# Transposing the merged attention heads with a DMA instead of TensorE and VectorE

## The edit

For every latent tile but the last, the sync engine issues a DMA transpose from `m_bf` to `mT` (both in SBUF), once both halves of the merged heads are written and the output projection of the tile before has read `mT`. The output projection waits for this DMA. The 8 transposes on TensorE, their PSUM bank in the rotation, their piece in the pacing (16 pieces become 15) and the copy on VectorE are left out for these tiles. The last tile, whose merge falls in the feed-forward stage, is treated as before. VectorE overwrites `m_bf` only after the DMA of the tile before has landed. In the queue of the sync engine the new DMA stands ahead of the transpose of the normed input in the same iteration.

```diff
@@ _bank_turns
-        if 0 <= m < NT:
-            uses += [("mT", m)]
@@ sp_program
+            def transpose_m(m):
+                sp.wait_ge(s_mA, m + 1)
+                sp.wait_ge(s_mB, m + 1)
+                sp.wait_ge(s_OP, 2 * m)
+                e.dma_start_transpose(out=mT[:], in_=m_bf[:]).then_inc(d_mT, 16)
...
                 if NX - 2 <= it < NX + 2:
                     load_xin(it - NX + 2)
+                if 0 <= m < NT - 1:
+                    transpose_m(m)
                 if 2 * PT <= it + 2 < NX:
                     transpose_xn(it + 2)
@@ pe_program
             def merge_transposes(m):
-                bank, before = banks.take(("mT", m), s_emT, m + 1)
+                bank, before = banks.take(("mT", m), s_emT, 1)
...
             def out_projection(m, h):
                 bank, before = banks.take(("out", m, h), s_x, 2 * m + h + 1)
-                pe.wait_ge(s_emT, m + 1)
+                if m < NT - 1:
+                    pe.wait_ge(d_mT, 16 * (m + 1))
+                else:
+                    pe.wait_ge(s_emT, 1)
...
-                return 16 + 2 * (it % 2 and (it + 1) // 2 < PT)
+                return 15 + 2 * (it % 2 and (it + 1) // 2 < PT)
...
-                if 0 <= m < NT:
-                    merge_transposes(m)
-                yield
@@ dve_program
             def merge_half(n, g):
-                dve.wait_ge(s_mTp, n)
+                dve.wait_ge(d_mT, 16 * n)
...
             def take_mT(m):
                 src = banks6[TURN["mT", m]]
                 dve.wait_ge(s_OP, 2 * m)
-                dve.on(e.tensor_copy(mT[:].rearrange("p k t -> p (k t)"), bf(src)), s_mTp, m + 1).then_inc(s_emT, 1)
+                dve.on(e.tensor_copy(mT[:].rearrange("p k t -> p (k t)"), bf(src)), s_mTp, 1).then_inc(s_emT, 1)
...
-                if 0 <= m < NT:
-                    take_mT(m)
                 if x < NX:
                     rope_add(x)
```

More of the change, by code:

```diff
@@ L438, in build @@
         d_xn2T = sem("d_xn2T")
-        d_xnT = sem("d_xnT")
+        d_xnT, d_mT = sem("d_xnT"), sem("d_mT")
         d_wg = [sem("d_wg%d" % g) for g in range(NG)]
```

## What the kernel has to compute

```python
h = _modulate(_rms_norm(x, norm1_g[l]), sh1, sc1)
q_a, k_a, v_a, q_b, k_b, v_b = _in_proj(h, w_in[l])           # 1024 -> 2304 columns
...
o_a = _window_gqa_latent(q_a, k_a, v_a, k_ac, v_ac, sink_a[l]) # 8 heads of 64
o_b = _neighbourhood_latent(q_b, k_b, v_b, k_bc, v_bc, rpb_b[l]) # 8 heads of 64
x_new = x + g1 * _merge(o_a, o_b, on_a[l], on_b[l], w_out[l])
h2 = _modulate(_rms_norm(x_new, norm2_g[l]), sh2, sc2)
x_new = x_new + g2 * _swiglu(h2, w_gate[l], w_up[l], w_down[l])

def _merge(o_a, o_b, g_a, g_b, w_out):
    return jnp.concatenate([_rms_norm(o_a, g_a), _rms_norm(o_b, g_b)], axis=-1) @ w_out
```

## Baseline

| | us |
|---|---|
| median of 3 timed runs | 1802.8 (1802.47 to 1803.15) |
| the profiled execution, its own time | 1801.61 |
| its span in the profile, slowest core | 1800.1 (cores 1788.0 to 1800.1) |

### One profiled run, no edit

How to read it: one execution, slowest core, us unless ns; L and a number is a source line. 1 busy time by engine, 2 the same in 40 slices (tenths; PEclk the granted TensorE clock), 3 DMA queues, 4 the chain that set the end, 5 groups by cost and what they waited for, 6 DMA issues and landing times.

```text
span 1800.1 us, 30373 instructions; the slowest of 8 cores (1788.0 to 1800.1 us)
## 1 busy us (share of the span) xinstructions
PE 1654.7 (92%) x11929; PEld 811.4 (45%) x12138; DVE 885.1 (49%) x1531; ACT 824.1 (46%) x1402; POOL 53.3 (3%) x70
## 2 busy tenths in 40 slices
PE   5887888989999998986799999999999999999998
PEld 2443444445544444444344444444444444444444
DVE  1377888888777777766233222232222322223212
ACT  2467888888888888776320221202213022030110
POOL 0110000000000000010100000000000000000000
PEclk9998999999999999998899999999999999999999
DMA  9864335443254222178841203122031220310101
GB/s 276 296 163 122 107 128 145 133 133 105 80 122 127 81 85 73 66 146 161 153 104 70 82 13 117 43 75 82 13 117 41 65 94 12 117 42 29 71 1 70
DMA packets 113534, 178.31 MB, mean 99 GB/s; under 512 B 58225, under 2 KB 75249, under 8 KB 113394
## 3 DMA queue, kind: packets, MB, share of 16 engines
q1 hardware_dynamic: 96562, 156.64, 27.5%
q0 software_dynamic: 16832, 19.73, 7.8%
HBM read 149.40 MB, written 33.55 MB: 102 GB/s over the span
## 4 chain that ended last, share of the span: by engine, by line
PE 58%; DVE 17%; ACT 10%; issue 8%; DMA 7%; SPq 1%; DVEq 0%; ACTq 0%
PE p_po L1015 17%; PE p_pss L987 17%; PE p_pss L993 16%; ACT t_P L1227 4%; DVE t_P L1336 3%; PE p_fb L825 2%; DVE t_qk_bf L1304 2%; PE p_fb L780 2%; DMA t_stage<-w_mod 1%; DMA xs_scratch<-t_xres 1%; DVE t_xnT L1270 1%; PE p_po L932 1%; DVE t_T L1286 1%; ACT t_sq L1078 1%; PE p_pss L734 1%
## 5 line engine op out<-in xcount | busy, mean ns | idle before, releaser
L1240 ACT ACTIVATE t_sg<-p_pss 128x512 f32<-128x512 f32 x176 | 105.1, 597 | 692.2 <-PE p_pss L987 678.7
L1227 ACT ACTIVATE t_P<-p_pss 128x1024 bf16<-128x1024 f32 x378 | 375.7, 1015 | 80.7 <-PE p_pss L905 61.6
L1589 DVE TENSOR_TENSOR t_actT<-p_pss,t_sg 128x512 bf16<-128x512 f32 x176 | 121.7, 691 | 454.8 <-PE p_pss L993 376.0
L987 PE MATMUL p_pss<-t_xn2T,t_wg 128*128 128x512 bf16 x1378 | 331.5, 381 | 13.8 <-ACT t_sg L1240 12.2
L993 PE MATMUL p_pss<-t_xn2T,t_wu 128*128 128x512 bf16 x1380 | 330.4, 380 | 1.5
L1015 PE MATMUL p_po<-t_wd,t_actT 128*128 128x512 bf16 x1380 | 303.7, 379 | 1.5
L780 PE MATMUL p_fb<-t_w_in_bf,t_xnT 128*128 128x512 bf16 (+1 forms) x1084 | 247.7, 360 | 17.0 <-DVE t_xnT L1270 6.4
L987 PEld LDWEIGHTS p_pss<-t_xn2T,t_wg 128*128 128x128 bf16 x1408 | 137.5, 98 | 178.7 <-ACT t_sg L1240 12.7
L993 PEld LDWEIGHTS p_pss<-t_xn2T,t_wu 128*128 128x128 bf16 x1408 | 137.6, 98 | 166.9 <-issue 0.8
L1015 PEld LDWEIGHTS p_po<-t_wd,t_actT 128*128 128x128 bf16 x1408 | 137.6, 98 | 166.3
L1603 DVE TENSOR_TENSOR t_tmp<-p_po,t_g_bc 128x512 f32<-128x512 f32 x64 | 44.3, 692 | 219.0 <-PE p_po L1015 219.0
(11 more groups left out here) (160 smaller groups left out, 1405.0 us busy)
## 6 DMA issues: line engine op xcount, KB each, us to landing
t_stage<-w_mod SPq DMA_DIRECT2D x24, 1024.0 KB, 10.2
t_xt<-x SPq DMA_DIRECT2D x32, 512.0 KB, 4.9
t_xres<-x SPq DMA_DIRECT2D x32, 512.0 KB, 3.4
xs_scratch<-t_xres SPq DMA_DIRECT2D x32, 512.0 KB, 3.7
t_xin<-xs_scratch SPq DMA_DIRECT2D x32, 512.0 KB, 4.5
t_xrs<-xs_scratch SPq DMA_DIRECT2D x32, 512.0 KB, 3.5
out<-t_xrs SPq DMA_DIRECT2D x32, 512.0 KB, 2.6
t_wf<-w_in SPq DMA_DIRECT2D x8, 640.0 KB, 16.2
```

The lines of the kernel that those rows point to most:

```text
L987: mm = e.matmul(pg[J % 2], wg[g][:, k, jj * 128:(jj + 1) * 128], xn2T[blk % 2][:, k, :], start=(k == 0), stop=(k == 7))
L1227: act.on(e.activation(P[:, G % RP, :], pss[G % 2][:], AF.Exp), s_S, G + 1).then_inc(s_P, 1)
L1240: act.on(e.activation(sg[:], pg[J % 2], AF.Silu), s_pg, J + 1).then_inc(s_sg, 1)
L1589: dve.on(e.tensor_tensor(actT[:, j, :], pu[J % 2], sg[:], ALU.mult), s_pu, J + 1).then_inc(s_hid, 1)
```

## Expected

The prediction saw no saturated engine in the 32 attention iterations, TensorE, VectorE and ScalarE handing one chain to each other. It took 31 x 0.5 us = 15.5 us from 1802.8, giving 1787 us, between 1778 and 1800.

## Measured

Slower: a run takes 1.7% more time than it did.

| | before | after |
|---|---|---|
| median of the timed runs, us | 1802.47 | 1835.15 |
| ratio to before, 95% interval | | 1.0169 (1.0151 to 1.0187) |
| profiled execution: its own time / span, us | 1801.61 / 1800.1 | 1833.16 / 1831.6 |
| TensorE matmul busy, us | 1654.7 | 1661.6 |
| VectorE busy, us | 885.1 | 873.7 |

The kernel became slower by 1.7%. In some runs (one of the changed kernel's five, at 1919.63 us) four of the cores show a lower granted clock and take longer; the medians here are of all runs and the ratios leave such runs out, so a ratio is not exactly the quotient of two medians.

What follows compares the result with a forecast made beforehand.

Steps and rivals of the forecast that it cites:

- The landing time: Each tile's new DMA transpose: lands in a median of 2.7 us, near 616.8, before the output projection would want it near 618.4.
- 1.6 us of slack: Merged heads to output projection: margin between the transpose's landing near 616.8 and the projection's want near 618.4.
- The prediction's strongest counter-case: Landings at the slowest seen, 5.7 us: TensorE stands still some 1.3 us a tile, near 1828 us; chance of slower 0.14.
- Some chunks shift by a slot, a short wait, a part of the gain: Pacing with one piece less: some projection chunks shift a slot, perhaps costing ScalarE a short wait; no size given.
- 31 times 0.5 us, because the copy and the transposes lie on the chain: Attention tiles: removing 0.61 us of transposes and 0.68 us of copy, overlapping and counted once, saves 15.5 us in all.

## Looking back

### Why the prediction was wrong

The prediction was 1787 us, faster; measured were 1835.15 us, 1.7% slower.

**The main cause.** In tiles 27 and 28 of the 31 the DMA transpose was issued while the packets of GpSimd's loads of the feed-forward weights took 96.8% of the DMA engines' time. It then landed after 18.0 and 13.3 us in place of 2.7, and TensorE, which works in order, waited 15.9 and 12.2 us for it; these two iterations are 24.2 us longer than before, of a loss of 31.5 us in the span of the slowest core. With the last five tiles transposed by TensorE again the ratio to the kernel before fell from 1.0169 to 1.0046. With the weight loads held back instead, the same two tiles took 18.1 and 18.2 us, and waits of 9.3 and 14.1 us appeared in the two tiles during which the loads then ran. The second cause is the pacing: with 15 pieces in place of 16, the second half of a projection chunk comes one attention slot later on TensorE, ScalarE waits 1.26 us for it in each iteration, and each tile takes 0.41 us more. The kernel before, with nothing changed but 15 pieces in place of 16, has the same 23.9 us of waits between 300 and 750 us and is slower by 0.32% (0.19 to 0.44).

**The landing time: right for 29 tiles, wrong for the two that matter.** The prediction took 2.7 us from the DMA transposes of the normed input, with 5.7 us as the worst, and found 1.6 us of slack for every tile. In the ordinary iterations that held: median 2.7 us, and of 29.2 us of waiting only 1.2 outside tiles 27 and 28 (28.0 us in two waits there). But the last of those reference transposes had been issued at 728 us, and in the kernel before the weight loads begin at 777 us. The sample held no transpose under the load that the new ones would meet, so its maximum was no bound. The trace of the kernel before had the hint: loads of 1024 KB on GpSimd's queue with a median of 35.3 us to landing, a peak in the DMA row where attention ends, and, from 790 to 830 us, the sync engine's own loads of `xres` landing after 9.9 us in place of 3.4.

**The prediction's strongest counter-case: right in direction, wrong in shape.** It let every landing be 5.7 us and charged 0.8 us a tile, near 1828 us. The measured time lies near that number by accident: no ordinary tile made TensorE wait more than 0.7 us on the slowest core or 1.0 us on any, and in two it waited 12 to 16 us.

**"Some chunks shift by a slot, a short wait, a part of the gain": the term was mis-sized.** The prediction saw the shift of the projection chunks but gave it no number. It is 1.26 us of ScalarE's waiting in an iteration and more than the whole gain: with 16 pieces and all the DMA transposes, tiles 18 and 19 took 44.94 us, with 15 pieces 46.29, and before the change 45.47. The kernel before, given 15 pieces, lost 8.2 us over tiles 3 to 26, where the changed kernel lost 8.9. Each engine paces its own list of pieces over the same slots; ScalarE's list was not changed, so its copy of the chunk kept its slot while TensorE's second half of the chunk moved to the next. The shift also removed a wait, that for the following chunk (10.4 us in that stretch with 16 pieces), but that one was 0.5 us each time.

**"31 times 0.5 us, because the copy and the transposes lie on the chain": the term was mis-sized.** The prediction counted 0.5 us a tile, 15.5 us in all, and worked out no reason for just that size. With 16 pieces in both kernels the removal is worth 0.53 us in tiles 18 and 19, 0.27 us a tile, and less over a longer stretch: tiles 3 to 26 took 544.45 us in place of 548.32, 0.16 us a tile. With 15 pieces in both, tiles 18 and 19 took 46.28 and 46.29 us: nothing. The waits suggest where it went; no run isolates it. With 16 pieces and no TensorE transposes, from 300 to 750 us, TensorE has a new wait for ScalarE's exponential, and a smaller one for the division:

```profile
PEld p_po L939 <- DVE t_o_sb L1356: 7.3, 16, 0.5
...
PE p_pss L920 <- ACT t_P L1234: 5.2, 19, 0.3
```

The wait of TensorE's weight loads for the division (the first line) was 12.3 us in the kernel before and is 7.3 here, so the copy had been partly on the path; the new 5.2 us for the exponential did not exist. A reading that fits is that the transposes had been done while ScalarE computed exponentials, and that TensorE now reaches the next scores too early. A chain that passes through an instruction does not say that the whole of it can be taken out: 0.68 us of copy and 0.61 us of transposes gave back 0.27 us at best.

**What stays open.** With 16 pieces, and the last five tiles transposed by TensorE, the kernel is 0.17% faster than before (0.02 to 0.31%), some 3 us. On the average of the eight cores it is 2.9 us ahead at the end of tile 26 and 1.5 us at the end of the span; what takes the difference was not taken apart. Nor is it shown why the removed work is worth so little.

On contention, the Trainium skill says, in DMA: Bandwidth & Descriptors, section Queues, rings and completion order, that each DMA engine takes turns between the queue rows with work, packet by packet. The trace agrees in direction: one transpose here is some 1056 packets (146269 - 113534, divided by 31), and beside the weight loads it was stretched from 2.7 to 18.0 us, while the load of `xres`, 512 KB, went from 3.5 to 9.8 us. No run here separates the number of packets from their kind.

### What to carry to other kernels

Take the landing time of a new DMA from transfers in the same stretch of the program, and look at what the other queues move at each of its issues, the last iterations before a change of stage above all; where the loads of the next stage run, keep the work on the engine. When a piece is taken out of one engine's paced list, leave its place empty or move the partner's piece as well, and compare slot by slot what the other engines take in which slot. Before a removed instruction is counted as a gain, ask what the engine would wait for next: here 0.16 to 0.27 us a tile were left of 1.3.

### What the runs showed of the hardware

- A DMA transpose of 128 x 1024 bf16 from SBUF to SBUF: 2.7 us from issue to landing in median, 1.24 us of it issue on the sync engine. While the weight loads' packets took 96.8% of the DMA engines' time, 18.0 us, and its issue alone took 6.75 us, in which the sync engine issued nothing else.
- The waits cost clock as well. In the windows view of the changed kernel the granted clock (the third number from the end) is 1.00 from 300 to 700 us, but in the stretches with the two waits:

```profile
800.00:818.00 18.00, 1.86 (x37) 1.29 (x37) 4.15 (x12) 3.41 (x5) 0.00 (x0) 0.64 1.15 190
818.00:836.00 18.00, 14.28 (x170) 7.82 (x170) 8.80 (x22) 11.61 (x17) 0.00 (x0) 0.78 1.17 173
836.00:850.00 14.00, 1.34 (x19) 1.04 (x18) 2.39 (x4) 1.94 (x4) 0.00 (x0) 0.50 1.01 152
```

In about the same stretches (800 to 818, 818 to 836 and 836 to 850 us) the kernel before was granted 0.89, 0.91 and 0.88. TensorE is busy 1.34 of 14 us in the last one of the changed kernel, at a granted 0.50, the lower level of 1.2 GHz; the first four matmuls of the output projection after the wait took 1.87 us where they take 1.02 us at full clock.
- The weight loads may slow the kernel before as well: tiles 27 and 28 took 21.1 us each there, and 18.1 and 18.2 us in the changed kernel with the loads held back; the two kernels differ in more than the loads, so this is an indication only.
